# RWKV inverses with 64-column right sides, and half of each result turned instead of multiplied

## The edit

The RWKV stage takes a new class, `PairInverse`, in place of `Inverse`; the Delta stage keeps `Inverse`. The inverse `t` is now stored as 64 columns, with the two diagonal blocks of a side one below the other. Of a level's three products two remain, `nl*t` and `tt*x`, each with 64 columns on the moving side and 128x128 weights as before. The transposed inverse `tt` is no longer multiplied: the two new blocks of `t` are turned by four 64x64 transposes (upper block) and four 64x64 matmuls with the identity (lower block), and ScalarE and VectorE copy them into `tt`. The last level now also makes `t`, since `tt` is turned from it. The turning of a level stands on TensorE behind the next level's `nl*t` of the same side. Outside the inverse, the `LakV` and `U` products compute the 64 columns of their own side only, instead of all 128 of which half was read.

```diff
--- before.py
+++ after.py
@@ -1989,6 +1989,130 @@
         return ("inv_new_tt", *self.key(len(self.levels) - 1))
 
 
+class PairInverse:
+    def __init__(self, stage, levels, side):
+        self.stage, self.k, self.levels, self.side = stage, stage.k, levels, side
+        self.steps = 2 * len(levels)
+    def at(self, buf, nt, tag, nt_signal, t_free, nl_free):
+        self.buf, self.nt, self.tag, self.nt_signal, self.t_free, self.nl_free = buf, nt, tag, nt_signal, t_free, nl_free
+        return self
+    def key(self, *what):
+        return (self.stage.n, self.tag, self.side, *what)
+    def rows(self, i):
+        return slice(64 * i, 64 * i + 64)
+    def level_of(self, s):
+        return (s + 1) // 2
+    def turn_pe(self, e, l):
+        k, b = self.k, self.buf
+        e.wait_ge(*k.ge("pair_t", *self.key(l)))
+        for i in range(2):
+            r = self.rows(i)
+            ps = k.banks.take(e, self.key("turned", l, i), (("pair_tt_low" if i else "pair_tt_up"), *self.key(l)))
+            for m in range(4):
+                o, block, ident = ps[r, m * 64:m * 64 + 64], b["t"][r, m, 0:64], k.par("ident", 64 * i, 64)[r, :]
+                mm = e.matmul(o, block, ident, start=True, stop=True) if i else e.transpose(o, block, ident)
+            mm.then_inc(*k.up("pair_turned", *self.key(l, i)))
+    def pe(self, e, s):
+        k, b, l = self.k, self.buf, self.level_of(s)
+        if s == 0:
+            ps = k.banks.take(e, self.key("t"), ("pair_t_first", *self.key(1)))
+            e.wait_ge(*k.ge("pair_begun", *self.key(1)))
+            for m in range(4):
+                mm = e.transpose(ps[:, m * P:(m + 1) * P], b["tt"][:, m, :], k.par("ident"))
+            mm.then_inc(*k.up("pair_tt_turned", *self.key()))
+        elif s % 2 == 0:
+            ps = k.banks.take(e, self.key("tx", l), ("pair_t", *self.key(l)))
+            e.wait_ge(*k.ge("pair_x", *self.key(l)))
+            if l > 1:
+                e.wait_ge(*k.ge("pair_tt_up", *self.key(l - 1)))
+                e.wait_ge(*k.ge("pair_tt_low", *self.key(l - 1)))
+            for m in range(4):
+                mm = e.matmul(ps[:, m * 64:m * 64 + 64], b["tt"][:, m, :], b["x"][:, m, 0:64], start=True, stop=True)
+            mm.then_inc(*k.up("pair_t_x", *self.key(l)))
+        else:
+            if l < len(self.levels):
+                ps = k.banks.take(e, self.key("x", l), ("pair_x", *self.key(l)))
+                e.wait_ge(*k.ge("pair_nl", *self.key(l)))
+                if l == 1:
+                    e.wait_ge(*k.ge("pair_t_first", *self.key(1)))
+                else:
+                    e.wait_ge(*k.ge("pair_t", *self.key(l - 1)))
+                for m in range(4):
+                    mm = e.matmul(ps[:, m * 64:m * 64 + 64], b["nl"][:, m, :], b["t"][:, m, 0:64], start=True, stop=True)
+                mm.then_inc(*k.up("pair_nl_t", *self.key(l)))
+            if l > 1:
+                self.turn_pe(e, l - 1)
+    def block64(self, ps):
+        return ps[:, 0:256].rearrange("p (m f) -> p m f", m=4)
+    def act(self, e, s):
+        k, b, l = self.k, self.buf, self.level_of(s)
+        if s == 0:
+            if self.t_free is not None:
+                e.wait_ge(*k.ge(*self.t_free))
+            e.wait_ge(*k.ge("pair_tt_turned", *self.key()))
+            for i in range(2):
+                r = self.rows(i)
+                e.activation(b["t"][r, :, 0:64], heads4(k.banks.at(*self.key("t")))[r, :, r], ACT.Copy).then_inc(*k.up("pair_t_first", *self.key(i)))
+        elif s % 2:
+            if l < len(self.levels):
+                if l > 1:
+                    e.wait_ge(*k.ge("pair_t_x", *self.key(l - 1)))
+                e.wait_ge(*k.ge("pair_nl_t", *self.key(l)))
+                e.activation(b["x"][:, :, 0:64], self.block64(k.banks.at(*self.key("x", l))), ACT.Copy).then_inc(*k.up("pair_x", *self.key(l)))
+            if l > 1:
+                r = self.rows(0)
+                e.wait_ge(*k.ge("pair_turned", *self.key(l - 1, 0)))
+                e.activation(b["tt"][r, :, r], self.block64(k.banks.at(*self.key("turned", l - 1, 0)))[r, :, :], ACT.Copy).then_inc(*k.up("pair_tt_up", *self.key(l - 1)))
+    def dve(self, e, s):
+        k, b, l = self.k, self.buf, self.level_of(s)
+        if s == 0:
+            e.wait_ge(*k.ge(*self.nt_signal))
+            if self.nl_free is not None:
+                e.wait_ge(*k.ge(*self.nl_free))
+            e.tensor_tensor(b["nl"][:, :, :], self.nt, four(k.par("level1")), ALU.mult).then_inc(*k.up("pair_begun", *self.key(0)))
+            e.wait_ge(*k.ge("pair_begun", *self.key(0)))
+            e.tensor_tensor(b["tt"][:, :, :], four(k.par("ident")), b["nl"][:, :, :], ALU.subtract).then_inc(*k.up("pair_begun", *self.key(1)))
+        elif s % 2 == 0:
+            e.wait_ge(*k.ge("pair_t_x", *self.key(l)))
+            if l > 1:
+                e.wait_ge(*k.ge("pair_turned", *self.key(l - 1, 1)))
+            e.tensor_tensor(b["t"][:, :, 0:64], b["t"][:, :, 0:64], self.block64(k.banks.at(*self.key("tx", l))), ALU.subtract).then_inc(*k.up("pair_t", *self.key(l)))
+        elif l > 1:
+            r = self.rows(1)
+            e.wait_ge(*k.ge("pair_turned", *self.key(l - 1, 1)))
+            e.tensor_copy(b["tt"][r, :, r], self.block64(k.banks.at(*self.key("turned", l - 1, 1)))[r, :, :]).then_inc(*k.up("pair_tt_low", *self.key(l - 1)))
+    def pool(self, e, s):
+        k, b, l = self.k, self.buf, self.level_of(s) + 1
+        if s % 2 or l >= len(self.levels):
+            return
+        if l == 1:
+            e.wait_ge(*k.ge("pair_begun", *self.key(1)))
+        else:
+            e.wait_ge(*k.ge("pair_nl_t", *self.key(l - 1)))
+        e.tensor_tensor(b["nl"][:, :, :], self.nt, four(k.par(f"level{self.levels[l]}")), ALU.mult).then_inc(*k.up("pair_nl", *self.key(l)))
+    def done(self):
+        return tuple((m, *self.key(len(self.levels) - 1)) for m in ("pair_tt_up", "pair_tt_low"))
 class Modulation:
 
 
@@ -2125,7 +2249,7 @@
         self.U_half, self.R_half = ([isb(f"{m}_half{i}", [P, 4, P]) for i in range(2)] for m in "UR")
         self.W, self.Stmp = isb("W", [P, 4, P]), isb("state_sum", [P, 4, P])
         inner.close()
-        self.inverses = [Inverse(self, self.LEVELS, par) for par in range(2)]
+        self.inverses = [PairInverse(self, self.LEVELS, par) for par in range(2)]
         i = w.take()
         self.gate_w = (i, w.mem(i))
         self.out0 = len(self.units)
@@ -2605,8 +2729,9 @@
             e.wait_ge(*k.ge("masked", n, it, par, "nl"))
             if par == 0:
                 e.wait_ge(*k.ge("tokens", n, it, "V"))
+            f = slice(par * 64, par * 64 + 64)
             for m in range(4):
-                mm = e.matmul(ps[:, m * P:(m + 1) * P], self.bufs[par]["nl"][:, m, :], self.tok["V"][:, m, :], start=True, stop=True)
+                mm = e.matmul(heads4(ps)[:, m, f], self.bufs[par]["nl"][:, m, :], self.tok["V"][:, m, f], start=True, stop=True)
             mm.then_inc(*k.up("lak_v", n, it, par))
         inv = [self.begin_inverse(par, it) for par in range(2)]
         k.modulation.fill(e, "PE", 1)
@@ -2631,9 +2756,11 @@
                     e.wait_ge(*k.ge("W", n, it, j))
                 else:
                     e.wait_ge(*k.ge("LakV", n, it, 1))
-                e.wait_ge(*k.ge(*inv[par].done()))
+                for signal in inv[par].done():
+                    e.wait_ge(*k.ge(*signal))
+                f = slice(par * 64, par * 64 + 64)
                 for m in range(4):
-                    mm = e.matmul(ps[:, m * P:(m + 1) * P], self.bufs[par]["tt"][:, m, :], (self.W if j else self.lv)[:, m, :], start=True, stop=True)
+                    mm = e.matmul(heads4(ps)[:, m, f], self.bufs[par]["tt"][:, m, :], (self.W if j else self.lv)[:, m, f], start=True, stop=True)
                 mm.then_inc(*k.up("U_product", n, it, j, par))
             if j < 3:
                 ps = k.banks.take(e, (n, "S", it, j), ("state_sum", n, it, j, 0))
@@ -2689,7 +2816,7 @@
             self.beside_act(e, it, s)
         if it == 3:
             for par in range(2):
-                e.wait_ge(*k.ge("inv_products", *inv[par].key(len(self.LEVELS) - 1)))
+                e.wait_ge(*k.ge("pair_turned", *inv[par].key(len(self.LEVELS) - 1, 1)))
             self.split_act(e, self.out0)
             self.split_act(e, self.out0 + 1)
         for j in (2 * q, 2 * q + 1):
```

## The program it belongs to

```python
def step(state, inp):
    r_t, d_t, k_t, v_t, kk_t, a_t = inp
    sa = jnp.einsum('bhij,bhj->bhi', state, -kk_t)
    state = (state * d_t[:, :, None, :] + sa[..., None] * (kk_t * a_t)[:, :, None, :]
             + v_t[..., None] * k_t[:, :, None, :])
    return state, jnp.einsum('bhij,bhj->bhi', state, r_t)
...
_, y = lax.scan(step, jnp.zeros((b, RWKV_HEADS, RWKV_HEAD_DIM, RWKV_HEAD_DIM), f32), xs)
```

## Baseline

| | |
|---|---|
| time, median of 3 runs | 2937.23 us (2936.66 to 2939.68) |
| the profiled execution's own time | 2938.9 us |
| its span in the profile | 2937.1 us |
| TensorE busy | 2777.1 us, 95% of the span |
| VectorE busy | 1286.8 us, 44% |
| ScalarE busy | 1121.8 us, 38% |
| GpSimd busy | 127.8 us, 4% |
| chain that ended last, share of TensorE | 89% |
| chain, lines 1927, 1935 and 1939 (the inverses' products, here and in the later Delta stage) | 2% each |

### Profiler output for the unedited kernel

One profiled execution on the slowest core, in us unless ns is written; L12 is line 12 of the kernel. 1 busy time (PEld: TensorE's weight loads), 2 busy tenths in 40 slices (PEclk: granted clock), 3 DMA queues, 4 the chain that ended last, 5 costly groups with the idle time before them and its releaser, 6 DMA issues.

```text
span 2937.1 us, 44160 instructions
## 1 busy us (share of the span) xinstructions
PE 2777.1 (95%) x18364; PEld 2190.7 (75%) x18364; DVE 1286.8 (44%) x2139; ACT 1121.8 (38%) x2023; POOL 127.8 (4%) x129
## 2 busy tenths in 40 slices
PE   8989889999999999999999999999899999999998
PEld 6879657887877887878797666666598876666665
DVE  5456257545547744665465122221286451122212
ACT  5454236445446422364453222222364342222222
POOL 0000000000000121200010000000001300000000
PEclk9999889999999999999999999999999999999999
DMA  8524657545435211064344899999742048999996
GB/s 333 200 103 173 263 223 271 204 170 213 176 127 192 96 58 58 30 229 183 118 174 170 334 418 417 415 416 417 321 146 85 1 158 330 416 417 413 418 415 256
DMA packets 96403, 701.55 MB, mean 239 GB/s; under 512 B 10688, under 2 KB 10816, under 8 KB 11328
## 3 DMA queue, kind: packets, MB, share of 16 engines
q1 hardware_dynamic: 96192, 698.59, 59.9%
HBM read 697.50 MB, written 1.05 MB: 238 GB/s over the span
## 4 chain that ended last, share of the span: by engine, by line
PE 89%; DVE 5%; ACT 3%; issue 2%; DMA 1%; SPq 0%; DVEq 0%; ACTq 0%
PE bank L1589 15%; PE bank L826 12%; PE bank L828 12%; PE bank L827 12%; PE bank L1649 8%; PE bank L1567 4%; PE bank L1676 4%; PE bank L1927 2%; PE bank L1935 2%; PE bank L1939 2%; PE bank L2601 1%; PE bank L1458 1%; PE bank L1461 1%; PE bank L1473 1%; DMA weight_ring<-weight_slots 1%
## 5 line engine op out<-in xcount | busy, mean ns | idle before, releaser
L1589 PE MATMUL bank<-weight_ring,packed_h 128*64 128x256 f32 x2176 | 285.4, 379 | 0.0
L826 PE MATMUL bank<-source_hi_lo,weight_hi_lo 128*128 128x256 f32 x864 | 252.2, 292 | 12.7 <-DVE source_hi_lo L816 8.9
L1589 PE MATMUL bank<-more_slots,packed_h 128*64 128x256 f32 x1920 | 257.0, 379 | 1.5 <-ACT packed_h L1576 1.5
L826 PE MATMUL bank<-gate_up_hi_lo,x_hi_lo 128*128 128x512 f32 x640 | 253.2, 396 | 1.4 <-DVE gate_up_hi_lo L944 1.4
L1589 PEld LDWEIGHTS bank<-weight_ring,packed_h 128*64 128x64 f32 x2176 | 196.4, 137 | 74.3 <-issue 18.1
L828 PE MATMUL bank<-gate_up_hi_lo,x_hi_lo 128*128 128x512 f32 x640 | 249.8, 390 | 0.0
L827 PE MATMUL bank<-gate_up_hi_lo,x_hi_lo 128*128 128x512 f32 x640 | 249.3, 390 | 0.0
L827 PE MATMUL bank<-source_hi_lo,weight_hi_lo 128*128 128x256 f32 x864 | 247.0, 286 | 0.0
L828 PE MATMUL bank<-source_hi_lo,weight_hi_lo 128*128 128x256 f32 x864 | 246.7, 286 | 0.0
L1589 PEld LDWEIGHTS bank<-more_slots,packed_h 128*64 128x64 f32 x1920 | 174.0, 137 | 69.7 <-issue 15.4
L785 DVE TENSOR_TENSOR weight_hi_lo<-weight_ring,weight_hi_lo 128x1024 fp32r<-128x1024 f32 x141 | 171.8, 1222 | 87.6 <-ACT weight_hi_lo L779 87.3
(11 more groups left out here) (569 smaller groups left out, 5329.4 us busy)
## 6 DMA issues: line engine op xcount, KB each, us to landing
weight_ring<-weight_slots SPq DMA_DIRECT2D x443, 1024.0 KB, 7.5
more_slots<-weight_slots SPq DMA_DIRECT2D x212, 1024.0 KB, 9.1
params_sb<-small_params SPq DMA_DIRECT2D x1, 3196.5 KB, 18.6
h_sb<-weight_slots SPq DMA_DIRECT2D x3, 1024.0 KB, 5.9
y_sb<-weight_slots SPq DMA_DIRECT2D x3, 1024.0 KB, 8.0
x_sb<-x_by_tokens SPq DMA_DIRECT2D x1, 1024.0 KB, 4.8
out_by_tokens<-x_sb SPq DMA_DIRECT2D x4, 256.0 KB, 2.2
params_sb<-small_params SPq DMA_DIRECT2D x1, 70.5 KB, 4.6
```

What stands on the lines that cost most here:

```text
L826: e.matmul(out, w[0], x[0], start=start, stop=False, skip_group_check=shared)
L1589: mm = e.matmul(ps[x * CAP:(x + 1) * CAP, m * FB:(m + 1) * FB], self.hc[:, c, (2 * (p % 2) + x) * CAP:(2 * (p % 2) + x + 1) * CAP], wt[:, ...
```

## Measured

The kernel now needs 2.1% more time.

The changed kernel took 3000.16 us (median of four runs, 2980.01 to 3012.76) against 2936.94 us: 2.1% slower, ratio 1.0211, 95% interval 1.0168 to 1.0254. The prediction was 2936 us, 2927 to 2946.

The account below looks back on a forecast made before the run. TensorE was taken to bound the four iterations, weight loads setting its products' floor. Inverse pairs going from 26.2 to 25.3-27.3 us, less the wait, gave -4 to +4 us in all: no measurable change, 2936 us, range 2927 to 2946.

Parts of the forecast that it names:

- the narrow products were to keep their 0.89 us: RWKV stage's four iterations: `nl*t`, `tt*x`, `LakV` and `U` products keep 0.89 us despite narrower right sides.
- drained arrays and extra copies: Small-weight turns between full products drain the array or wait for two extra copies: 0.3 us a turn, 12 us in all.
- narrow products save nothing: Products with 128x128 weights: narrower right sides buy little, since weight loads are the floor.
- products of 40 columns that start every 110 ns: Profile reading: 128x128-weight instructions with 40 columns start as often as those with 128, 3.4 us over 31 gaps.
- The sum: An iteration's inverse pair: 26.2 us before; after, ten products a side (17.8 us) plus ten turns (7.5 to 9.5 us).
- The forecast's strongest other way: Turns between full products cost 0.3 us each, giving 2948 us; slower by over 0.2% had chance 0.22.
- 63 ns for an instruction with 64x64 weights: Turn estimate: starts every 63 ns (16.1 us over 255 gaps); eight plus four small transposes make 0.75 to 0.95 us.
- VectorE's wait of 0.22 us: At a pair of `nl*t`, VectorE's late subtraction costs 0.22 us; it should go, half-size copies hiding behind the other side.

## Afterwards

### Why the prediction was wrong

**The main cause.** TensorE's granted clock falls to half in the RWKV stage. In the changed kernel it is 1.00 from 1010 to 1030 us and 0.50 from 1040 to 1050 us (1.2 of 2.4 GHz), with TensorE busy for the whole 20 us from 1030 to 1050 us; in the second iteration's inverse it is 0.50 for 50 us. A product of 64 columns goes from 0.89 to 1.71 us, a level of the inverse from 5.74 to 10.41 us. Summed over the stage the clock falls short by 76.8 us of full-speed time, against 5.1 us before the change. With the inverse's products given 128 columns again (the same 64 twice) and nothing else changed, the clock held in the inverses and the kernel took 2954.77 us instead of 3000.16: some 1.5% of the 2.1% is this. Widening `LakV` and `U` as well left no fall in the stage at all, and 2950.49 us, 0.53% over the kernel before: that is the price of the turns.

**What sinks it: for most of the loss, two parts of the change together.** The kernel before with each product given as two of 64 columns, and no turns, kept a clock of 1.00 in its inverses (one pair in each of the four iterations) and lost only 1.7 us over the stage's windows. The changed kernel with wide products and its 64x64 turns kept it in its inverses too. With narrow products and small turns the stage lost 76.8 us; with narrow products and turns by 128x128 matmuls 17.0 us. The small turns are not what starts every fall: with full-size turns the clock fell to 0.50 in the second inverse as well, but was back within 11 us, and in the changed kernel it fell there ahead of that inverse's first turn, and stayed down. In its third inverse four instructions with 512 columns followed the fall, and the clock was full again behind them. Narrow `LakV` and `U` add falls of their own among waits: alone they made the kernel before 0.29% slower. Not told apart is whether the turns matter for their small tiles, for the transposes among them, or for the gap that each leaves behind it (about 0.14 us); with wide products all were there and the clock held. Why the clock falls at different places in equal inverses stays open too.

**The step that failed.** The prediction added up products and turns at their durations at full clock, and gave a change of TensorE's clock no term and no reason for leaving it out: the narrow products were to keep their 0.89 us, and in the stretches at half clock they took 1.71 us. It named drained arrays and extra copies as the way to be slower, not the clock.

**What was right: narrow products save nothing.** It was read from products of 40 columns that start every 110 ns. Sixteen instructions of 64 columns with 128x128 weights took 1.79 us, 112 ns each, at full clock. The Trainium skill, page "TensorE: Matmul & The Clock Gate", section "LDWEIGHTS (loading the stationary operand)", says that a weight load's time goes by the columns of the weights; its figure gives an estimate of 107 ns for 128 of them. The 112 ns from one instruction to the next agree with it; the record of a single load is longer, 192 ns.

**What was mis-sized: the turns at full clock.** The sum put the inverses of an iteration at 25.3 to 27.3 us (a turn 0.75 to 0.95 us), against 26.2 before. With products, `LakV` and `U` at 128 columns and the clock full it took 29.25 us behind the second side's transposes: turns of 0.95 us, the upper bound, and 0.2 us more for every product that follows one, which the sum had at nothing. Over the four iterations that came to 10.8 us, so this step too would have carried the time past the forecast's 2946 us; the run measured 16 us (10 to 21) over the kernel before. The forecast's strongest other way had such a cost, 0.3 us a turn, 12 us in all and 2948 us. It had the mechanism, but that the kernel whose clock stays up took 2950.49 us is in part luck: the kernel before took 2934.40 us beside it, not 2936, and the cost is 0.2 us a product and longer turns. The turn's price was also read wrongly: 63 ns for an instruction with 64x64 weights spans two bursts of 128 with other products between them (4.42 and 7.01 us, 35 and 55 ns each); in the turn the twelve instructions took 79 ns each. VectorE's wait of 0.22 us did go, as forecast, but the gap behind the turns took its place.

**The rule on idle time does not cover it.** The same page of the Trainium skill, Part 1, "The HAM clock gate", has the engine's recent busy-ness release the throttle and blames idle gaps for its return. Here TensorE's rows show it busy 15.50 us of the 15.50 us before the fall, from 1015.60 to 1031.10 us. Idle time does not explain this fall, and the measurement decides. The fall in the second inverse came about 1 us behind short waits: in the 5.41 us up to 1085.44 us TensorE was busy for 3.93 us. In the same stretch ahead of the first inverse it was busy for 3.94 us, and there the clock held for 18 us more.

### What to carry to other kernels

Before narrowing fp32 matmuls, ask what bounds an instruction: if it is the weight load, fewer columns save nothing, and they can cost the clock. Read the granted clock of the stage whenever TensorE stays busy and everything takes twice as long; doubling the columns with repeated data is a cheap test, for here more work in the array made the kernel 1.5% faster. Turns by 64x64 transposes and matmuls between full products cost twice here: their own 0.95 us, no less than a full product, and 0.14 to 0.2 us in the product that follows.

### What the hardware showed unexpectedly

- The clock fell to 0.50 under a TensorE that the trace shows busy for all of the 15.5 us before, and the runs of one kernel spread with it: spans of 2978.2 to 3011.0 us at mean clocks of 0.967 to 0.954.
- Products with 128x128 weights behind a turn of 64x64 instructions took 1.09 us with 128 columns and 1.03 us with 64, instead of 0.89; behind a turn by 128x128 matmuls they took 0.84 us with 64.
- Four instructions with 512 columns in the middle of the third inverse were followed by a full clock for the rest of it (1.00 from 1190 to 1210 us), in a stream that elsewhere ran at 0.50 for 50 us.
